# Retention products from rounded operands in three passes, and the last k tiles of the HGRN2 output as two units

## The chip, the cores and the metric

The kernel runs on one core of a Trainium2 chip. The metric is device time in microseconds (us) of one execution; three executions of the kernel before are shown, and one execution was profiled. Engines are named as in the profile: PE is TensorE (matmuls), PEld its weight loads, DVE is VectorE, ACT ScalarE, POOL GpSimd (also written Pool), SP SyncE, which only issues DMAs here.

## The reference, cut to what matters

A stack of layers over 512 tokens of width 1024, with 16 meta tokens ahead of them (528 columns): forgetting attention and a gated FFN, HGRN2 and a second FFN, then a hybrid layer of retention and stick-breaking attention with a third FFN. The change touches the output projection of HGRN2 and the retention.

```python
# HGRN2, at its end: heads normalised and gated, then a 1024x1024 projection, added to h
o = rms_norm(o, o_gain).reshape(B, L, D) * jax.nn.sigmoid(g)
h = h + o @ w_out
# retention, four heads of 256 (q, k) and 512 (v): written by chunks in the reference, it equals
scores = (q @ k.T) * decay          # decay: 0 above the diagonal, gamma**(t - s) below
y = scores @ v                      # then a group norm, a gate and an output projection
```

## The kernel before, in words

Activations lie transposed, features on the 128 partitions and tokens along the free dimension: h, xh and xl are [128, 8, 528], one row of 528 columns per 128 features (a k tile). Every dense projection works with operands split in two: xh is x rounded to fp32r, xl the rest; wh and wl likewise for a weight tile. A product is then three fp32r passes, wh by xh, wh by xl, wl by xh. pe_group (L413 on) writes these out for one column tile of the result; 528 columns are two matmuls of 264 (line 445), and where a phase is "narrow" they are one of 512 (line 441).

Weights come in *units*: up to 128 rows x 128 columns x 8 k tiles. SP loads a unit into one of four raw slots (sp_unit, DMA at L389), ACT rounds it into wh (act_hi, L404), DVE subtracts to get wl (dve_lo, L408). There are two slots of wh and wl, so the split of unit u waits until PE has done unit u - 2 (semaphore mm_done). A Phase object numbers units and PSUM groups of a stage. Every engine runs its own program in order, with semaphores between them; split_ahead(eng, f, ph, i, uj) splits the unit that follows unit uj.

**HGRN2 output.** y has 8 k tiles, one per head. In the last head's turn (phase PH_HGL) PE already does the first 6 k tiles (HG_EARLY) of all 8 column tiles, the groups "early(m)", and DVE adds each to h (L2057). The last head's result then passes PE's sum of squares (L895), ACT's rsqrt (hgrn_rsqrt, L501 and L503), DVE's hgrn_out (L2019 to L2023), ACT's yh and DVE's yl (hgrn_lo, L2029), which sets y_ready. Phase PH_HGOUT then does k tiles 6 and 7: eight units of 128 columns with 2 k tiles each, 12 matmuls of 264 columns per column tile. Its residual on ACT and DVE does per column tile: the split of the next unit, DVE's add to h (dve_add_h, L516), ACT's xh and square (act_x, L463 and L471), DVE's xl (dve_x, L475). POOL adds up the squares (pool_ssq, L486), and PE sums them over partitions behind the first group of the next phase, PH_UP1, the FFN (pe_sum, L496). PH_UP1's first group takes xh and xl row by row as x_ready says.

**Retention.** ret(i) runs for four heads: three in a loop and the last one unrolled. Its order on PE: group(0) to group(2) of projections, transposes of v's four full token tiles into banks 4 to 7 (L991), group(3), transposes of v's last 16 tokens into bank 7 (L996), group(4), the products of decayed scores and values (L1003), then group(5), group(6) and so on. ACT copies the transposed v out of PSUM to r_vt (L1145); r_s is the scores times the decay table (DVE, L2151). The products are plain fp32: per e of 4 blocks of 128 value features and per j of 5 token tiles, with 512, 400, 272, 144 and 16 columns. r_y is their result, copied by ACT; POOL and PE then take means. DVE's part is a loop over seven units: split(uj), then take(uj), which moves a projection group out of PSUM.

The stick-breaking attention later sums with rounded operands of the same shapes: tri_r and one_r against s_sh and s_sl (L1045).

## Time and profile before

| | us |
|---|---|
| median of three runs | 2936.13 |
| lowest and highest of them | 2931.22, 2941.09 |
| the profiled execution, its own time | 2934.11 |
| its span, first to last instruction | 2932.4 |

The page gives busy time and share of the span per engine; in a row of windows the clock is the granted TensorE clock as a share of full speed, 2.4 GHz. Timelines list instructions in order of time, merged where neighbours are alike: start, duration, engine, line, operation, tiles (out<-in), partitions x elements, count, and in brackets the idle time before it with what ended it. Matmuls are pipelined, so the durations of neighbours overlap, and their pace is read from their starts.

### The profile page before, as it was taken

The numbers are of one execution on the slowest core, as the hardware profiler recorded it, in microseconds if no ns is written. First come the engines' busy times: TensorE is split into PE (matmuls) and PEld (weight loads), VectorE is DVE, ScalarE is ACT, GpSimd is POOL, SyncE is SP. The second block draws the span as 40 slices with busy tenths as digits, with TensorE's granted clock in tenths as the row PEclk, the third lists the DMA queues.
The fourth block names the chain that finished last, engine by engine and source line by source line (L and its number), as shares of the span: only waits on it lengthen the run. The fifth ranks groups of instructions, "written<-read, shape, count | busy, mean of one in ns | idle before, by whom it ended". The sixth has DMA issues, their size and how long they took to land.

```text
span 2932.4 us, 46554 instructions
## 1 busy us (share of the span) xinstructions
PE 2839.7 (97%) x17851; PEld 2501.2 (85%) x17851; DVE 1501.4 (51%) x2168; ACT 1120.2 (38%) x1795; POOL 210.7 (7%) x177
## 2 busy tenths in 40 slices
PE   7999899999989999799999999999999999799998
PEld 7889799999989999799888888787888778588886
DVE  6767755553367775555533355364433335544422
ACT  4444443332245553433322223223344453422232
POOL 1000010000122220100001001001000000200000
PEclk9999999999999999899999999999999999899999
DMA  4222122323321111233233232332211112233322
GB/s 122 63 72 72 44 87 86 93 85 93 88 88 54 50 49 39 85 93 93 83 99 102 71 97 64 89 89 58 81 49 50 50 43 87 64 93 94 96 87 75
DMA packets 419559, 225.63 MB, mean 77 GB/s; under 512 B 7589, under 2 KB 416422, under 8 KB 419350
## 3 DMA queue, kind: packets, MB, share of 16 engines
q1 hardware_dynamic: 416438, 211.45, 24.9%
q0 software_dynamic: 2256, 10.32, 1.1%
q10 hardware_dynamic: 784, 2.75, 0.3%
q8 instruction: 55, 0.90, 0.1%
q14 instruction: 26, 0.21, 0.0%
HBM read 222.36 MB, written 2.13 MB: 77 GB/s over the span
## 4 chain that ended last, share of the span: by engine, by line
PE 63%; DVE 5%; issue 2%; ACT 1%; POOL 0%; DVEq 0%; ACTq 0%; POOLq 0%
PE ps L441 34%; PE ps L445 17%; PE ps L1045 2%; PE ps L861 2%; PE ps L1003 1%; PE ps L1066 1%; PE ps L1034 1%; PE ps L970 1%; DVE wl L408 1%; PE ps L906 1%; PE ps L1038 0%; DVE h L526 0%; DVE rl L2188 0%; DVE xl L475 0%; PE ps L895 0%
## 5 line engine op out<-in xcount | busy, mean ns | idle before, releaser
L408 DVE TENSOR_TENSOR wl<-raw,wh 128x1024 fp32r<-128x1024 f32 (+4 forms) x429 | 518.5, 1209 | 400.5 <-ACT wh L404 397.0
L404 ACT ACTIVATE wh<-raw 128x1024 fp32r<-128x1024 f32 (+4 forms) x429 | 428.4, 999 | 729.2 <-PE ps L441 395.1
L445 PE MATMUL ps<-xh,wh 128*128 128x264 f32 x2736 | 569.7, 289 | 13.4 <-DVE xl L475 6.0
L445 PE MATMUL ps<-xl,wh 128*128 128x264 f32 x2736 | 557.9, 285 | 0.0
L445 PE MATMUL ps<-xh,wl 128*128 128x264 f32 x2736 | 557.5, 285 | 0.0
L445 PEld LDWEIGHTS ps<-xh,wh 128*128 128x128 f32 x2736 | 428.4, 189 | 24.1 <-issue 6.1
L445 PEld LDWEIGHTS ps<-xl,wh 128*128 128x128 f32 x2736 | 425.6, 189 | 0.0
L445 PEld LDWEIGHTS ps<-xh,wl 128*128 128x128 f32 x2736 | 424.4, 189 | 0.0
L441 PE MATMUL ps<-xh,wh 128*128 128x512 f32 x976 | 392.2, 402 | 17.9 <-DVE xl L475 14.1
L441 PE MATMUL ps<-xl,wh 128*128 128x512 f32 x976 | 388.5, 398 | 0.0
L441 PE MATMUL ps<-xh,wl 128*128 128x512 f32 x976 | 386.1, 396 | 0.0
L441 PEld LDWEIGHTS ps<-xh,wh 128*128 128x128 f32 x976 | 184.5, 189 | 67.1 <-DVE xl L475 13.4
L441 PEld LDWEIGHTS ps<-xh,wl 128*128 128x128 f32 x976 | 185.2, 190 | 42.2
L441 PEld LDWEIGHTS ps<-xl,wh 128*128 128x128 f32 x976 | 184.7, 189 | 41.4 <-issue 1.4
L441 PE MATMUL ps<-hidh,wh 128*128 128x512 f32 x352 | 138.8, 394 | 0.4 <-DVE wl L408 0.4
L441 PE MATMUL ps<-hidh,wl 128*128 128x512 f32 x352 | 138.9, 395 | 0.0
L441 PE MATMUL ps<-hidl,wh 128*128 128x512 f32 x352 | 138.1, 392 | 0.0
L1729 DVE TENSOR_TENSOR pre<-ps,rstd 128x528 f32<-128x528 f32 (+1 forms) x66 | 46.4, 702 | 168.7 <-PE ps L445 110.4
L1729 DVE TENSOR_TENSOR t<-ps,rstd 128x512 f32<-128x512 f32 (+1 forms) x66 | 46.0, 697 | 145.7 <-PE ps L441 103.9
L486 POOL TENSOR_TENSOR ssq<-ssq,sq 128x528 f32<-128x528 f32 (+1 forms) x56 | 81.9, 1462 | 394.8 <-ACT sq L471 290.2
L1729 DVE TENSOR_TENSOR rt<-ps,rstd 128x512 f32<-128x512 f32 (+1 forms) x53 | 36.9, 697 | 141.7 <-PE ps L441 101.9
L488 POOL COPY ssq<-sq 128x528 f32<-128x528 f32 (+1 forms) x8 | 6.6, 826 | 1389.2 <-ACT sq L471 1130.5
(319 smaller groups left out, 4039.5 us busy)
## 6 DMA issues: line engine op xcount, KB each, us to landing
raw<-in_w_in SPq DMA_DIRECT2D x88, 512.0 KB, 4.0
raw<-in_ffn_w_gate SPq DMA_DIRECT2D x44, 512.0 KB, 3.8
raw<-in_ffn_w_up SPq DMA_DIRECT2D x44, 512.0 KB, 3.9
raw<-in_w_ffn_in SPq DMA_DIRECT2D x44, 512.0 KB, 3.8
raw<-in_fox_w_in SPq DMA_DIRECT2D x33, 512.0 KB, 4.1
raw<-in_hgrn_w_in SPq DMA_DIRECT2D x32, 512.0 KB, 4.0
raw<-in_ffn_w_down SPq DMA_DIRECT2D x32, 448.0 KB, 3.4
raw<-in_ffn_w_down SPq DMA_DIRECT2D x16, 512.0 KB, 3.6
```

Of the source, the lines that this page charges most:

```text
L404: nc.scalar.activation(wh[:, v % 2, 0:nk, :], raw[:, v % RAW_SLOTS, 0:nk, :], ACT.Copy).then_inc(s("w_hi"), 1)
L408: nc.vector.tensor_tensor(wl[:, v % 2, 0:nk, :], raw[:, v % RAW_SLOTS, 0:nk, :], wh[:, v % 2, 0:nk, :].bitcast(F32), ALU.subtract).then_in ...
L441: last = nc.tensor.matmul(ps[:, bank, 0:SEQ], w[:, slot, kk, :], x[:, k0 + k, META:L], start=first, stop=end_)
L445: last = nc.tensor.matmul(ps[:, bank + b, 0:HALF], w[:, slot, kk, :], x[:, k0 + k, b * HALF:(b + 1) * HALF], start=first, stop=end_)
L486: nc.gpsimd.tensor_tensor(ssq[:, t0:L], ssq[:, t0:L], sq[:, m % 2, t0:L], ALU.add).then_inc(s("sq_used"), 1)
L861: last = nc.tensor.matmul(ps[:, 2 + k % 2, P * c:P * (c + 1)], left[:, P * c:P * (c + 1)], right[:, P * c:P * (c + 1)], start=True, stop=True)
L906: last = nc.tensor.matmul(flat[:, at:at + TOK[j]], g_left[:, j * (j - 1) // 2 + c, :], g_f[:, P * j:P * j + TOK[j]], start=True, stop=True)
L970: last = nc.tensor.matmul(flat[0:TOK[j], at:at + SEQ - QFIRST[j]], rt[:, 2 + c, P * j:P * j + TOK[j]], rt[:, c, META + QFIRST[j]:L], start ...
L1003: last = nc.tensor.matmul(ps[:, 4 + e, QFIRST[j]:SEQ], r_vt[0:k, j, P * e:P * (e + 1)], r_s[0:k, QSTRIP[j]:QSTRIP[j] + SEQ - QFIRST[j]], s ...
L1034: nc.tensor.matmul(flat[:, QSTRIP[j]:QSTRIP[j] + SEQ - QFIRST[j]], s_k[lo:hi, P * j:P * j + P], s_q[lo:hi, QFIRST[j]:SEQ], start=(j < 3), ...
L1045: return nc.tensor.matmul(dst, w[:, :], src, start=False, stop=last, skip_group_check=True)
L1729: return V.tensor_tensor(shown(ph, gj, dst), out_of(ph, gj), shown(ph, gj, rstd[:, :]), ALU.mult)\
```

## The change

Retention: r_vt becomes r_vh (rounded by ACT's copy) and r_vl (DVE: PSUM less r_vh); r_s gets a rounded copy r_sh (ACT, three pieces R_RUNS) and a rest r_sl, written in place of r_s. Each product becomes three passes over all 128 partitions, with the rows beyond the 16 of the last tile set to zero. PE waits for r_lo (DVE) where it waited for r_vt_ready (ACT). r_vl shares its place with r_y and r_sum.

HGRN2 output: PH_HGOUT becomes two units, each one k tile of all 1024 columns, loaded as whole rows of the weights. Both sit in the two wh and wl slots while PE goes over the eight column tiles; late_mm tells DVE of each finished column tile, and mm_done frees the slots in the last one. The second unit's split stands ahead of hgrn_rsqrt and hgrn_out. ACT's squares run three column tiles behind; the split of the FFN's first unit stands at the last column tile.

The stick-breaking part drops a semaphore (sb_tables).

```diff
@@ -66,6 +66,7 @@
 N_QSTRIP = 1456
 QBANKS = ((0, 512), (512, 912), (1024, N_QSTRIP))
+R_RUNS = (0, QBANKS[1][1], P), (QSTRIP[2], QSTRIP[4], P), (QSTRIP[4], N_QSTRIP, TAIL)
@@ -99,7 +100,9 @@
 PH_HG = Phase(PH_HGP, HG_H - 1, K8, HG_BANKS)
 PH_HGL = Phase(PH_HG, 1, [[KT]] + [[HG_EARLY]] * KT, HG_BANKS)
-PH_HGOUT = Phase(PH_HGL, 2, [[KT - HG_EARLY]] * 4, (0, 2) if (PH_HGL.g0 + PH_HGL.gpi) % 2 else (2, 0))
+
+PH_HGOUT = Phase(PH_HGL, 1, [[KT]] * (KT - HG_EARLY), (0, 2) if (PH_HGL.g0 + PH_HGL.gpi) % 2 else (2, 0))
+PH_HGOUT.gpi = KT
 HG_OFF, HG_OFF_TAILS = (0, 512, 384), 768
@@ -284,11 +287,14 @@
     rh = a.take("rh", [P, KT // 2, L], F32R)
     rl = a.take("rl", [P, KT // 2, L], F32R)
-    r_vt = a.take("r_vt", [P, NTT, RET_DV])
-    r_s = a.take("r_s", [P, N_QSTRIP])
+    r_vh = a.take("r_vh", [P, NTT, RET_DV], F32R)
+    r_s, r_sl = (place(n, [P, N_QSTRIP], t, a.at)[0] for n, t in (("r_s", F32), ("r_sl", F32R)))
+    a.take("r_s_room", [P, N_QSTRIP])
+    r_sh = a.take("r_sh", [P, N_QSTRIP], F32R)
     decay = a.take("decay", [P, N_QSTRIP])
     rotary = a.take("rotary", [P, 2, L])
     r_t = a.take("r_t", [P, 2, L])
+    r_vl = place("r_vl", [P, NTT, RET_DV], F32R, a.at)[0]
     r_y = a.take("r_y", [P, 4, SEQ])
     r_sum = a.take("r_sum", [P, SEQ])
@@ -622,8 +628,9 @@
         for m in range(KT):
             sp_unit(sp, PH_HGL, 0, 1 + m, f(0, P * m))
-        f = cols(dram["hgrn_w_out"][0], 0, 4 * P, HG_EARLY, KT - HG_EARLY)
-        stream(PH_HGOUT, lambda i, uj: f(i, P * uj))
+        for uj in range(PH_HGOUT.upi):
+            k = HG_EARLY + uj
+            sp_unit(sp, PH_HGOUT, 0, uj, dram["hgrn_w_out"][0][P * k:P * (k + 1), :].rearrange("p (m n) -> p m n", n=P))
         up(PH_UP1, dram["ffn_w_gate"][1], dram["ffn_w_up"][1])
         down(PH_DOWN1, dram["ffn_w_down"][1])
@@ -956,9 +963,22 @@
         loop(pe, HG_H - 1, hgrn, 1)
         hgrn(HG_H - 1, True)
-        for i in range(2):
-            for gj in range(4):
-                pe_group(pe, PH_HGOUT, i, gj, yh, yl, ("y_ready", KT + HG_EARLY) if i + gj == 0 else None, HG_EARLY)
+        for m in range(KT):
+            bank = PH_HGOUT.banks[(PH_HGOUT.g0 + m) % 2]
+            pe.wait_ge(s("psum_free"), PH_HGOUT.g0 + m + 1)
+            for uj in range(PH_HGOUT.upi):
+                k, slot = HG_EARLY + uj, (PH_HGOUT.u0 + uj) % 2
+                if m == 0:
+                    pe.wait_ge(s("w_split"), unit(PH_HGOUT, 0, uj) + RAW_SLOTS + 1)
+                    pe.wait_ge(s("y_ready"), KT + k + 1)
+                for n, (w, y) in enumerate(((wh, yh), (wh, yl), (wl, yh))):
+                    for b in range(2):
+                        last = nc.tensor.matmul(ps[:, bank + b, 0:HALF], w[:, slot, m, :], y[:, k, b * HALF:(b + 1) * HALF],
+                                                start=(uj + n == 0), stop=(uj + 1 == PH_HGOUT.upi and n == 2))
+                if m == KT - 1:
+                    last.then_inc(s("mm_done"), 1)
+            if m < KT - 1:
+                last.then_inc(s("late_mm"), 1)
         feed_forward(1, PH_UP1, PH_DOWN1, 3, 3)
@@ -991,17 +1011,18 @@
             last.then_inc(s("r_vt_mm"), 1)
             group(3)
-            pe.wait_ge(s("r_vt_ready"), 2 * i + 1)
+            pe.wait_ge(s("r_lo"), 3 * i + 2)
             for e in range(4):
                 last = nc.tensor.transpose(ps[0:TAIL, 7, P * e:P * (e + 1)], rt[:, 4 + e, SEQ:L], ident)
             last.then_inc(s("r_vt_mm"), 1)
             group(4)
-            pe.wait_ge(s("r_vt_ready"), 2 * i + 2)
+            pe.wait_ge(s("r_lo"), 3 * i + 3)
             for e in range(4):
                 for j in range(NTT):
-                    k = TOK[j]
-                    last = nc.tensor.matmul(ps[:, 4 + e, QFIRST[j]:SEQ], r_vt[0:k, j, P * e:P * (e + 1)],
-                                            r_s[0:k, QSTRIP[j]:QSTRIP[j] + SEQ - QFIRST[j]], start=(j == 0), stop=(j == NFULL))
+                    for n, (v, sc) in enumerate(((r_vh, r_sh), (r_vh, r_sl), (r_vl, r_sh))):
+                        last = nc.tensor.matmul(ps[:, 4 + e, QFIRST[j]:SEQ], v[:, j, P * e:P * (e + 1)],
+                                                sc[:, QSTRIP[j]:QSTRIP[j] + SEQ - QFIRST[j]],
+                                                start=(j + n == 0), stop=(j == NFULL and n == 2))
             last.then_inc(s("r_y_mm"), 1)
             group(5)
@@ -1026,7 +1047,6 @@
             pe_group(pe, PH_SBP, 0, gj, xh, xl)
         pe.wait_ge(s("psum_free"), evacuated(PH_SBP, 0, 1))
-        pe.wait_ge(s("sb_tables"), 4)
         def sb_z(b):
@@ -1442,12 +1462,21 @@
             hgrn_square(i)
             split(8)
+            split_ahead(act, act_hi, PH_HGOUT, 0, 0)
             hgrn_rsqrt(i)
             hgrn_hi(i)
         hgrn(0)
         loop(act, HG_H - 1, hgrn, 1)
         hgrn(HG_H - 1, True)
-        residual(PH_HGOUT, 3, ROW_FFN + KT)
+        for m in range(KT):
+            if m == KT - 1:
+                split_ahead(act, act_hi, PH_HGOUT, 0, 1)
+            act.wait_ge(s("psum_free"), evacuated(PH_HGOUT, 0, m))
+            copy(xh[:, m, :], h[:, m, :], scale=col(gains, m + ROW_FFN + KT)).then_inc(s("xh_ready"), 1)
+            if m >= 3:
+                act_square(act, 3, m - 3, m - 3, h[:, m - 3, :])
+        for m in range(KT - 3, KT):
+            act_square(act, 3, m, m, h[:, m, :])
         up(1, PH_UP1, 3)
         residual(PH_DOWN1, 4, ROW_MIXPRE)
@@ -1474,14 +1503,18 @@
             split(0)
             split(1)
+            act.wait_ge(s("r_s_ready"), i + 2)
+            for c0, c1, k in R_RUNS:
+                last_ = copy(r_sh[0:k, c0:c1], r_s[0:k, c0:c1])
+            last_.then_inc(s("r_hi"), 1)
             split(2)
             gate(2)
             act.wait_ge(s("r_vt_mm"), 2 * i + 1)
-            copy(r_vt[:, 0:NFULL, :], ps[:, 4:8, :]).then_inc(s("r_vt_ready"), 1)
+            copy(r_vh[:, 0:NFULL, :], ps[:, 4:8, :]).then_inc(s("r_hi"), 1)
             split(3)
             gate(3)
             act.wait_ge(s("r_vt_mm"), 2 * i + 2)
-            copy(r_vt[0:TAIL, NFULL, :], ps[0:TAIL, 7, :]).then_inc(s("r_vt_ready"), 1)
+            copy(r_vh[0:TAIL, NFULL, :], ps[0:TAIL, 7, :]).then_inc(s("r_hi"), 1)
             split(4)
             gate(4)
@@ -1519,10 +1552,10 @@
         tables_for(act, "ln_exp")
-        copy(ident_r[:, :], ident).then_inc(s("sb_tables"), 1)
+        copy(ident_r[:, :], ident)
...
@@ -2114,12 +2147,22 @@
             hgrn_tail(i)
             early(7)
+            split_ahead(dve, dve_lo, PH_HGOUT, 0, 0)
             hgrn_out(i)
             hgrn_lo(i)
         hgrn(0)
         loop(dve, HG_H - 1, hgrn, 1)
         hgrn(HG_H - 1, True)
-        residual(PH_HGOUT, 3, ROW_FFN + KT)
+        for m in range(KT):
+            if m < KT - 1:
+                dve.wait_ge(s("late_mm"), m + 1)
+            else:
+                dve.wait_ge(s("mm_done"), group_end(PH_HGOUT, 0, PH_HGOUT.upi - 1))
+            V.tensor_tensor(two(h[:, m, :]), two(h[:, m, :]), out_of(PH_HGOUT, m), ALU.add).then_inc(s("psum_free"), 1)
+            if m:
+                dve_x(dve, 3, m - 1, ROW_FFN + KT)
+        split_ahead(dve, dve_lo, PH_HGOUT, 0, 1)
+        dve_x(dve, 3, KT - 1, ROW_FFN + KT)
         up(1, PH_UP1, 3)
         own(V.tensor_copy(h[:, :, 0:META], meta2[:, :, :]))
@@ -2162,7 +2205,21 @@
             for uj in range(7):
                 split(uj)
+                if uj == 3:
+                    dve.wait_ge(s("r_hi"), 3 * i + 2)
+                    V.tensor_tensor(r_vl[:, 0:NFULL, :], ps[:, 4:8, :], r_vh[:, 0:NFULL, :].bitcast(F32), ALU.subtract)\
+                        .then_inc(s("r_lo"), 1)
+                if uj == 4:
+                    dve.wait_ge(s("r_hi"), 3 * i + 3)
+                    V.tensor_tensor(r_vl[0:TAIL, NFULL, :], ps[0:TAIL, 7, :], r_vh[0:TAIL, NFULL, :].bitcast(F32),
+                                    ALU.subtract).then_inc(s("r_lo"), 1)
                 take(uj)
+                if uj == 1:
+                    V.memset(r_vl[:, NFULL, :].bitcast(F32), 0.0)
+                    dve.wait_ge(s("r_hi"), 3 * i + 1)
+                    for c0, c1, k in R_RUNS:
+                        last_ = V.tensor_tensor(r_sl[0:k, c0:c1], r_s[0:k, c0:c1], r_sh[0:k, c0:c1].bitcast(F32), ALU.subtract)
+                    last_.then_inc(s("r_lo"), 1)
             dve.wait_ge(s("r_mu_mm"), i + 1)
             for e in range(4):
@@ -2203,6 +2260,9 @@
                 if m == 4 and not last:
                     decayed(i + 1)
+        own(V.memset(r_vh[:, NFULL, :].bitcast(F32), 0.0))
+        for t in (r_sh, r_sl):
+            own(V.memset(t[:, QSTRIP[4]:N_QSTRIP].bitcast(F32), 0.0))
         dve.sem_inc(s("r_rot_add"), 1)
         for uj, (what, part) in enumerate(RET_NEXT):
             split_ahead(dve, dve_lo, PH_RETP, 0, uj)
```

## Rows read from the trace of the kernel before

**Rows 1.** The page: busy us, share of the span and instructions by engine.
```profile
PE 2839.7 (97%) x17851; PEld 2501.2 (85%) x17851; DVE 1501.4 (51%) x2168; ACT 1120.2 (38%) x1795; POOL 210.7 (7%) x177
```

**Rows 2.** Windows: length, busy us (instructions) of five engines, clock, DMA share, GB/s.
```profile
1172.42:1208.64 36.22, 19.88 (x98) 17.86 (x97) 22.55 (x28) 14.60 (x25) 9.62 (x7) 0.72 0.24 69
1177.50:1186.60 9.10, 7.30 (x30) 6.72 (x30) 5.10 (x7) 3.15 (x6) 2.25 (x2) 0.50 0.11 31
...
1196.90:1206.95 10.05, 7.02 (x30) 6.15 (x28) 6.47 (x8) 5.07 (x9) 3.92 (x3) 0.50 0.54 155
```

**Rows 3.** Timeline of PE, HGRN2 output to the FFN's first product.
```profile
1177.53 0.81 PE L445 MATMUL ps<-yh,wh 128*128 128x264 f32 x2 [4.03 <-DVE yl L2029]
...
1205.77 0.64 PE L445 MATMUL ps<-yl,wh 128*128 128x264 f32 x2
1206.21 0.64 PE L445 MATMUL ps<-yh,wl 128*128 128x264 f32 x2
1208.64 0.48 PE L445 MATMUL ps<-xh,wh 128*128 128x264 f32 x2 [1.79 <-issue]
```

**Rows 4.** The chain that ended last: start, length, what, count.
```profile
1154.14 4.41 PE ps L445 x36
```

**Rows 5.** PE's waits from 1172 to 1222: for whom, us, times, longest.
```profile
PE ps L445 <- DVE wl L408: 10.5, 6, 3.1
PE ps L445 <- DVE yl L2029: 4.0, 1, 4.0
PE ps L445 <- issue: 1.8, 1, 1.8
```

**Rows 6.** Timeline of DVE in the HGRN2 output.
```profile
1177.39 0.42 DVE L408 TENSOR_TENSOR wl<-raw,wh 128x256 fp32r<-128x256 f32 x1
...
1185.36 1.51 DVE L408 TENSOR_TENSOR wl<-raw,wh 128x256 fp32r<-128x256 f32 x1
...
1205.53 0.77 DVE L475 SCALAR_TENSOR_TENSOR xl<-h,gains,xh  x1 [1.19 <-ACT xh L463]
1206.88 1.66 DVE L408 TENSOR_TENSOR wl<-raw,wh 128x1024 fp32r<-128x1024 f32 x1 [0.59 <-ACT wh L404]
1208.46 0.69 DVE L516 TENSOR_TENSOR h<-h,ps 128x528 f32 x1
```

**Rows 7.** Timeline of PE in the first retention head.
```profile
1652.84 0.60 PE L996 MATMUL ps<-square,rt 128*16 128x128 f32 x4
...
1658.84 10.97 PE L1003 MATMUL ps<-r_s,r_vt 128*128 128x512 f32 x40
1669.74 0.50 PE L441 MATMUL ps<-xh,wh 128*128 128x512 f32 x1
```

**Rows 8.** Timelines of ACT and DVE in the first retention head.
```profile
1640.13 1.06 ACT L404 ACTIVATE wh<-raw 128x1024 fp32r<-128x1024 f32 x1 [4.81 <-PE ps L445]
...
1645.71 0.69 DVE L1729 TENSOR_TENSOR rt<-ps,rstd 128x512 f32<-128x512 f32 x1 [3.26 <-PE ps L441]
...
1647.45 1.88 ACT L1145 ACTIVATE r_vt<-ps 128x2048 f32<-128x2048 f32 x1 [0.39 <-PE ps L991]
...
1650.31 1.23 DVE L408 TENSOR_TENSOR wl<-raw,wh 128x1024 fp32r<-128x1024 f32 x1 [3.91 <-ACT wh L404]
```

**Rows 9.** Windows after another pause of PE.
```profile
342.00:343.00 1.00, 0.48 (x3) 0.51 (x3) 0.97 (x2) 0.11 (x1) 0.00 (x0) 0.50 0.00 0
...
347.00:348.00 1.00, 1.00 (x8) 0.95 (x8) 0.96 (x3) 0.36 (x1) 0.00 (x0) 1.00 0.00 0
```

**Rows 10.** Timeline near the start: xl and POOL's additions beside each other.
```profile
16.39 12.25 DVE L475 SCALAR_TENSOR_TENSOR xl<-h,gains,xh 128x528 fp32r<-128x528 f32 x8
...
17.79 12.03 POOL L486 TENSOR_TENSOR ssq<-ssq,sq 128x528 f32<-128x528 f32 x7 [0.15 <-POOL ssq L488]
```

**Rows 11.** Timeline of PE in stick-breaking: sums of rounded operands.
```profile
2096.95 1.28 PE L1045 MATMUL ps<-s_sh,one_r 128*128 128x400 f32 x10
2098.09 1.36 PE L1045 MATMUL ps<-s_sl,one_r 128*128 128x400 f32 x10
```

More of the change, by code:

```diff
@@ L1521, in _ @@
         tables_for(act, "ln_exp")
-        copy(ident_r[:, :], ident).then_inc(s("sb_tables"), 1)
-        copy(later_r[:, :], neg_tri, scale=1e30).then_inc(s("sb_tables"), 1)
-        copy(tri_r[:, :], neg_tri).then_inc(s("sb_tables"), 1)
-        copy(one_r[:, :], neg_one).then_inc(s("sb_tables"), 1)
+        copy(ident_r[:, :], ident)
+        copy(later_r[:, :], neg_tri, scale=1e30)
+        copy(tri_r[:, :], neg_tri)
+        copy(one_r[:, :], neg_one)
         plain(PH_SBP)
```

## The prediction

> **What bounds the kernel now.** I read the page first: PE is busy for 97% of the span [rows 1], so a gain must come either from PE work that gets shorter or from the few places where PE stands still. The change touches two such places, so I read the waits of PE, then its timeline, in each, and last the timelines of the engines that feed it.
>
> The HGRN2 output stage is the one place of the two where PE is not the bound. From its first product to the first product of the next FFN it takes 1208.64 - 1172.42 = 36.22 us, of which PE is busy 19.88 [rows 2, 3]. Its 96 products need far less: 36 products of this shape took 4.41 us where nothing stopped them, 0.1225 each [rows 4], so 11.8 us. The waits are 4.0 for the last row of y, 10.5 for six splits of weights (wl) and 1.8 of issue [rows 5]. The rest is the clock: it was granted at half (1.2 GHz) in two stretches [rows 2]; a pair of products then starts every 1206.21 - 1205.77 = 0.44 us [rows 3] where 2 x 0.1225 = 0.245 is the full rate. It fell first in the pause of 4.03 before the last row of y [rows 3]. The splits are late because each of the eight units is only 12 products long, and DVE does for each of them a split, an add and an xl; and a split of 256 columns, 0.42 alone, takes 1.51 where it meets one of Pool's additions [rows 6].
>
> The retention products are a PE block: 40 matrix instructions in 10.97 us per head, from 1658.84 to the next group at 1669.74, so 10.9, in four heads; PE waits for nothing before it [rows 7].
>
> **Part 1, HGRN2 output.** Both units (k tiles 6 and 7 of all eight column tiles) are now split before the last row of y exists, so the six wl waits inside the stage go. The two 128x1024 splits in front of it: the first replaces one of the same size. The second waits for the last early group, on ACT just ahead of the rsqrt that leads to the last row of y. It costs the chain at most ACT's half of it, 1.06 [rows 8], and at least nothing, as the rsqrt has to wait for PE's sum of squares in any case; that sum starts at the same moment, so I take a value near the low end, 0.2. The DVE half lies beside the rsqrt. The wait for y stays, so PE resumes at 1177.7 instead of 1177.53 [rows 3]. What it resumes with is the clock at half. Where PE worked on without a pause after an earlier fall, the clock was half from 342.5 and full at 347, after some 4.5 us [rows 9]; I take 5 (bounds 3.5 and 7). In 5.0 us PE does 5.0 / 0.44 = 11.4 pairs of the remaining 45; the other 33.6 x 0.245 = 8.2 at full rate: 1190.9 if nothing else binds.
>
> Now DVE: per column tile it adds (0.69) and makes xl of the tile before (0.77) [rows 6], 1.46 against PE's 12 x 0.1225 = 1.47, so it just keeps up. But the squares now start at tile 3, so Pool's eight additions run one behind the other beside these xl. Where xl and Pool's additions ran against each other before, seven additions took 12.03 us, 1.72 each, and eight xl 12.25 [rows 10]. With 1.72 per tile from tile 4 on, PE's last product ends near 1191.4, and DVE is one step behind.
>
> What is late next is the entry to the FFN. Both weight slots belong to the stage until its last column tile, so the split of the first FFN unit can only be made at the end. Before, it lay ahead of the last add; in the new order DVE does the rest of xl 5, then add 7, xl 6, the split, and last xl 7; ACT has its half only after xh 6 and a square. From 1191.4: about 0.95 + 0.7 + 1.1 + 1.66 [rows 6], with 0.1 for each of the hand-overs, 4.8 to 5.1: PE starts the FFN at about 1196.5, in place of 1208.64. Bounds: 1194.7 if Pool never holds DVE, 1199.5 if it always does. That pause of 5.1 is longer than the one in which the clock fell before (4.03 [rows 3]), so I count half clock for 5 us of the FFN, which costs 5 x (1 - 0.245 / 0.44) = 2.2. Before, the FFN began at full clock. Sum: 1208.64 - 1196.5 = 12.1 gained, 2.2 given back: **9.9 us**, bounds 5.5 and 13.5. The loads (two of 4 KB rows in place of eight) are issued earlier and lie under the early groups; if that cover were gone a landing of 4 us would be seen once.
>
> **Part 2, retention.** A head's products go from 20 fp32 (two hardware passes each) to 60 of rounded operands. By the Sb sums, whose operands are rounded in the same way, ten products of 400, 2 x 272, 3 x 144 and 4 x 16 columns took 2098.09 - 2096.95 = 1.14 us [rows 11]. The widths of the new block are 512, 400, 272, 144 and 16. Wide ones go at about 2.16 columns per ns (264 in 0.1225 [rows 4]): 0.235, 0.185, 0.126; what is left of the 1.14 after 400 and 2 x 272 is 0.70 for the seven narrow ones, 0.10 each. So one e block is 3 x (0.235 + 0.185 + 0.126 + 0.10 + 0.10) = 2.24, a head 8.95, against 10.9: 1.95 gained. Bounds: narrow ones at 0.125 give 1.35, at 0.08 they give 2.4.
> The Trainium skill, page "FP8 and Floating Point Precision", section "TensorE Precision Notes", counts a true FP32 product as four passes; three in place of four would make the block 0.75 x 10.9 = 8.2 and the gain 2.7. The rows put the narrow products above that, so I stay with 1.95.
>
> The price is a new wait. The transposes of the tail write bank 7, which the rest r_vl must have been read from first, so PE waits for DVE at r_lo where it waited for ACT's copy. Order on DVE: split(3) starts at 1650.31 and takes 1.23 [rows 8], so r_vl starts at 1651.55. Its 128x2048 from PSUM: ACT's copy of the same tile took 1.88, and two 128x1024 subtractions would take 2.46 [rows 8]; I take 2.3. It ends at 1653.85; PE began those transposes at 1652.84 [rows 7]. With the hand-over that is a stall of **1.1 us**, bounds 0.7 and 1.6. Behind the waiting PE instruction lies group(4); behind r_vl on DVE lie take(3) and, by it, ACT's silu, tail copy and split(4), each 1.5 later, but all are wanted only by group(5) or at the end of group(4), 5.6 later. The tail's rest is done some 1.3 before group(4) ends: nothing. r_sh on ACT (1344 columns, about 1.7) lies in a gap of ACT of 4.81, and r_sl with the memset on DVE (about 2.4) in one of 3.26 that DVE spends waiting for group(2) [rows 8]; if that cover were gone it would be 2.4 a head. After the block everything depends on r_y_mm and moves with it. Net 1.95 - 1.1 = 0.85 a head, **3.4 us** in four; bounds 1 lost and 7 gained.
>
> The three memsets ahead of the retention lie beside its first group (cover gone: under 1 us, once), and the dropped Sb wait on four copies that end long before costs and brings nothing.
>
> **Sum.** 9.9 + 3.4 = 13.3. The profiled execution took 2934.11 for a span of 2932.4; 2934.1 - 13.3 = 2920.8, so 2921. The median of the three runs, 2936.13, lies 2.0 above the profiled one, within their own scatter of 2931 to 2941; I add nothing for it.
>
> **The rivals.**
> A: DVE, held by Pool at every xl and at the split, becomes the bound of the stage. For it: the splits that fell into Pool's additions already took their full length on top [rows 6]. Against it: the 1.72 of [rows 10]. Then a tile takes 1.47 (Pool) + 0.77 = 2.24 from tile 4 on, the FFN starts at 1199.5, and with a pause of 7 to 8 the half clock lasts some 8 us of it (3.6): 9.1 - 3.6 = 5.5 gained, with retention 8.9: 2925.
> The Trainium skill's page "SBUF — State Buffer", section "Who interferes with whom", says just this: a VectorE instruction with two SBUF inputs and a GpSimd one that reads SBUF exclude each other for the whole instruction. The 1.66 agrees with it; the 1.72 lies between.
> B: retention brings nothing, because narrow products cost more than 0.10 or the stall is at 1.6 and more: 9.9 alone, 2924.
> C: the clock holds at the entry to the FFN, since Pool hardly holds DVE, and the stall is at its low end: 13.5 + 5, 2916.
> D, slower than before: the new wait at r_lo turns into a pause that takes the clock. It would have to last as long as the 4.03 after which the rows show half clock; with 4.5 of pause and 2.2 for the clock, against 1.95, each head loses 4.7, 19 in all, less 9.9: 2943. It decides from about 3.5 us of pause, that is r_vl at twice the price of two 128x1024 subtractions; nothing in [rows 8] shows DVE that slow on PSUM.
> E: the change doesn't do what it says would be PE still waiting for wl inside the HGRN2 output; the order of the code excludes it but for the first FFN unit.
>
> **How the numbers follow.** Forecast 0.52, A 0.18, B 0.12, C 0.12, D 0.06. The predicted time is the forecast's, 2921. Range 2910 to 2931: from C with its bounds, less 5, to A and B with 6 more for a clock that returns later than I count; D is left out. About 0.3% (8.8 us) is what a measurement of this kernel can tell from no change. Faster by more: most of the forecast (0.46), C (0.12), and some half of A and B (0.15), 0.73. Slower: most of D, 0.04. The rest, 0.23, is the same.
>
> **What would show it.** In the trace after: no wait on wl between the HGRN2 output's first and last product; one wait of 4 for yl as before; a pause of about 5 ahead of the FFN's first product, with half clock behind it; the FFN's first product 12 us earlier than 1208.64; retention products in about 9.0 per head; a PE wait of about 1.1 on r_vl ahead of the tail's transposes, four times. It would be wrong if that wait is missing or above 2, if the products take over 10, or if the FFN starts after 1200.

## The result, and the profile after

The changed kernel takes 2921.25 us (median of five runs, 2919.62 to 2923.85), the kernel before in the same comparison 2935.37; the ratio is 0.9953, 95% interval 0.9939 to 0.9968. The profiled execution took 2923.85 for a span of 2922.1, so the span is 10.3 shorter than that of before. The medians lie 14.1 apart: single executions of one kernel differ by several us.

The page of the changed kernel, busy time by engine, answers to [rows 1]: 6.9 us less on PE, 16.6 more on DVE.

```profile
PE 2832.8 (97%) x17931; PEld 2508.3 (86%) x17931; DVE 1518.0 (52%) x2189; ACT 1124.1 (38%) x1801; POOL 211.9 (7%) x177
```

To see where the 10.3 came from I follow marks on PE's timeline. First the kernel before: the sum of squares in the FFN, the sum in the retention's projection, its second group, the first head's scores, and the first and the last z of stick-breaking (its products of lnt and s_k).

```profile
1214.57 1.05 PE L496 MATMUL ps<-ssq,square 128*128 128x264 f32 x4
...
1587.98 1.05 PE L496 MATMUL ps<-ssq,square 128*128 128x264 f32 x4
...
1592.01 0.47 PE L441 MATMUL ps<-xh,wh 128*128 128x512 f32 x1 [2.98 <-DVE wl L408]
...
1623.01 5.12 PE L970 MATMUL ps<-rt 128*128 128x512 f32 x20
...
2086.13 2.62 PE L1034 MATMUL ps<-lnt,s_k 64*128 64x512 f32 x10
...
2407.81 2.62 PE L1034 MATMUL ps<-lnt,s_k 64*128 64x512 f32 x10
```

The same timeline of the changed kernel, with the HGRN2 output ahead of it, which answers to [rows 3], and the first head's products, which answer to [rows 7]. In the brackets, issue stands for a wait for which the profile names no releaser; the one at 1196.30 ends with DVE's split of the FFN's first unit, shown further down.

```profile
1177.87 0.78 PE L976 MATMUL ps<-yh,wh 128*128 128x264 f32 x2 [4.24 <-DVE yl L2062]
...
1183.29 0.45 PE L976 MATMUL ps<-yh,wh 128*128 128x264 f32 x2
...
1191.17 0.40 PE L976 MATMUL ps<-yh,wl 128*128 128x264 f32 x2
1196.30 0.78 PE L451 MATMUL ps<-xh,wh 128*128 128x264 f32 x2 [4.72 <-issue]
...
1200.39 0.44 PE L451 MATMUL ps<-xh,wh 128*128 128x264 f32 x2
...
1204.08 1.05 PE L502 MATMUL ps<-ssq,square 128*128 128x264 f32 x4
...
1577.49 1.05 PE L502 MATMUL ps<-ssq,square 128*128 128x264 f32 x4
1582.46 0.52 PE L447 MATMUL ps<-xh,wh 128*128 128x512 f32 x1 [3.92 <-DVE wl L414]
...
1613.45 5.12 PE L990 MATMUL ps<-rt 128*128 128x512 f32 x20
...
1644.23 0.60 PE L1016 MATMUL ps<-square,rt 128*16 128x128 f32 x4 [0.80 <-DVE r_vl L2210]
...
1650.26 0.39 PE L1023 MATMUL ps<-r_sh,r_vh 128*128 128x512 f32 x1
...
1650.95 0.34 PE L1023 MATMUL ps<-r_sh,r_vh 128*128 128x400 f32 x1
...
1651.89 0.23 PE L1023 MATMUL ps<-r_sh,r_vh 128*128 128x144 f32 x1
...
1652.48 0.48 PE L1023 MATMUL ps<-r_sh,r_vh 128*128 128x512 f32 x1
1652.80 0.39 PE L1023 MATMUL ps<-r_sl,r_vh 128*128 128x512 f32 x1
...
1659.40 0.47 PE L447 MATMUL ps<-xh,wh 128*128 128x512 f32 x1
...
2073.27 2.63 PE L1054 MATMUL ps<-lnt,s_k 64*128 64x512 f32 x10
...
2396.51 2.62 PE L1054 MATMUL ps<-lnt,s_k 64*128 64x512 f32 x10
```

Read down the two. At the FFN's sum the changed kernel is 10.49 ahead and keeps it to the projection's sum. At the first scores it is 9.56 ahead: 0.93 was lost where PE waits 3.92 in place of 2.98. Over the heads it gains again, to 12.86 at the first z. At the last z it is 11.30 ahead, so 1.56 went inside stick-breaking, which the change does not touch, and another 1.0 went behind it. The six wl waits of [rows 5] are gone; the wait for y stays. In the heads PE waits for nothing new but r_vl, by its waits from 1640 to 2070 four times:

```profile
PE ps L1016 <- DVE r_vl L2210: 3.2, 4, 0.8
```

The product behind the wait for y starts at 1177.53 and 1177.87 here, but over the twelve traces of the next section between 1175.10 and 1181.00, so a distance from the span's start is good to a few us only. The experiments therefore count from mark to mark.

### The profile page after: what moved, and what is told of

Its sections match the earlier page's. It is cut to its first block, busy times and chain, and to the rows that moved or that the text cites. A ratio compares the mean times of both kernels' runs of the same rounds, so it can differ in the third digit from the quotient of the medians.

```text
span 2922.1 us, 46610 instructions
## 1 busy us (share of the span) xinstructions
PE 2832.8 (97%) x17931; PEld 2508.3 (86%) x17931; DVE 1518.0 (52%) x2189; ACT 1124.1 (38%) x1801; POOL 211.9 (7%) x177
## 4 chain that ended last, share of the span: by engine, by line
PE 62%; DVE 5%; issue 3%; ACT 1%; POOL 0%; DVEq 0%; ACTq 0%; POOLq 0%
PE ps L447 34%; PE ps L451 17%; PE ps L1065 2%; PE ps L868 2%; PE ps L1086 1%; PE ps L1054 1%; PE ps L1023 1%; PE ps L990 1%; DVE wl L414 1%; PE ps L913 1%; PE ps L976 0%; PE ps L1058 0%; DVE xl L481 0%; DVE r_vl L2210 0%; DVE rl L2245 0%
## 5 line engine op out<-in xcount | busy, mean ns | idle before, releaser
L414 DVE TENSOR_TENSOR wl<-raw,wh 128x1024 fp32r<-128x1024 f32 (+3 forms) x423 | 511.5, 1209 | 400.0 <-ACT wh L410 396.3
L410 ACT ACTIVATE wh<-raw 128x1024 fp32r<-128x1024 f32 (+3 forms) x423 | 426.1, 1007 | 727.3 <-PE ps L447 395.6
```

Of the source, the lines that this page charges most:

```text
L410: nc.scalar.activation(wh[:, v % 2, 0:nk, :], raw[:, v % RAW_SLOTS, 0:nk, :], ACT.Copy).then_inc(s("w_hi"), 1)
L414: nc.vector.tensor_tensor(wl[:, v % 2, 0:nk, :], raw[:, v % RAW_SLOTS, 0:nk, :], wh[:, v % 2, 0:nk, :].bitcast(F32), ALU.subtract).then_in ...
```

## The experiments

Each trace is reduced to four distances between such marks: from the first product after the wait for y to the FFN's sum (y-sum); from the projection's sum to the first scores (sum-scores); a head's period, a third of the distance from the first head's product block to the fourth's; and from the first z to the last (z-z). Ratios are to the kernel before run beside them.

| kernel | y-sum | sum-scores | head | z-z | median us | ratio, 95% |
|---|---|---|---|---|---|---|
| before | 37.04 | 35.03 | 112.44 | 321.68 | | |
| after | 26.21 | 35.96 | 111.65 | 323.24 | 2921.25 | 0.9953 (0.9939 to 0.9968) |
| after_again | 25.58 | 35.98 | 111.67 | 323.24 | 2922.22 | 0.9956 (0.9942 to 0.9969) |
| e1_hgrn_only | 25.87 | 33.48 | 112.46 | 321.68 | 2924.88 | 0.9964 (0.9950 to 0.9978) |
| e2_ret_only | 37.04 | 35.98 | 111.67 | 323.23 | 2931.51 | 0.9988 (0.9979 to 0.9997) |
| e3_tail_bank | 25.58 | 36.03 | 110.62 | 321.68 | 2919.56 | 0.9942 (0.9929 to 0.9956) |
| e4_memsets_later | 26.38 | 35.04 | 111.67 | 323.24 | 2922.11 | 0.9949 (0.9931 to 0.9966) |
| e5_squares_last | 27.54 | 35.98 | 111.67 | 321.68 | 2929.29 | one run |
| e6_split_first | 24.55 | 37.02 | 111.67 | 321.69 | 2921.49 | 0.9956 (0.9943 to 0.9970) |
| e7_rest_twice | 25.59 | 35.99 | 114.91 | 323.23 | 2934.15 | 0.9997 (0.9988 to 1.0007) |
| e9_zero_later | 25.53 | 32.28 | 111.69 | 323.22 | 2917.97 | 0.9943 (0.9929 to 0.9957) |
| e8_all_three | 23.94 | 32.64 | 110.65 | 321.68 | 2912.08 | 0.9923 (0.9909 to 0.9936) |

**Each part alone.** The first experiment is the changed kernel with the retention as it was, the second with the HGRN2 output as it was.

```diff
-            pe.wait_ge(s("r_lo"), 3 * i + 2)
+            pe.wait_ge(s("r_vt_ready"), 2 * i + 1)
...
-                    for n, (v, sc) in enumerate(((r_vh, r_sh), (r_vh, r_sl), (r_vl, r_sh))):
...
+                    k = TOK[j]
```

> The kernel before with the HGRN2 part of the change alone. My theory: the two parts add, and this one brings the 10.5 us by which the sum of PE's second FFN group moves between the two traces (1214.57 to 1204.08); in the retention nothing changes, its head period stays at 112.46 us. Span 10 to 11 us shorter than before, ratio near 0.9964. Rival 1, that the HGRN2 part gives its gain back at a later wait (a load, the clock), so that retention carries the result: span shorter by less than 7, ratio over 0.9975. Rival 2, that HGRN2 carries the whole result and retention nothing: 12 us or more, ratio under 0.9959.

```diff
-PH_HGOUT = Phase(PH_HGL, 1, [[KT]] * (KT - HG_EARLY), (0, 2) if (PH_HGL.g0 + PH_HGL.gpi) % 2 else (2, 0))
-PH_HGOUT.gpi = KT
+PH_HGOUT = Phase(PH_HGL, 2, [[KT - HG_EARLY]] * 4, (0, 2) if (PH_HGL.g0 + PH_HGL.gpi) % 2 else (2, 0))
```

> The kernel before with the retention part of the change alone. My theory: head period 112.46 to 111.64 us, 0.82 in each of four heads, so 3.3 gained, less 0.9 for the three memsets ahead of the retention, which make PE wait 3.9 in place of 3.0 for the weight rest of its second group: 2.4 us net, ratio near 0.9992. The products run from 10.9 to 9.1 us per head, and PE waits 0.8 for r_vl ahead of the tail's transposes. Rival 1, that the memsets cost nothing by themselves and the 0.9 was lost to the HGRN2 part (a later clock, other loads): PE's wait there is 3.0 and the gain 3.3. Rival 2, that the products' gain is eaten by the stall: head period within 0.2 of 112.46, span the same or longer.

The shares add up within their intervals: 0.36% (10.6 us of 2935) and 0.12% (3.5) against 0.47% and 0.44% for the whole. Head and y-sum change only with their own part. In the second, PE's wait for wl in the projection is 3.92 without any HGRN2 edit, and 2.98 in the first, so the 0.93 belongs to the retention's memsets. In the first, sum-scores is 33.48, shorter than before, although the wait is the same; timeline of PE, and a window (behind the five engines stand the clock, the DMA share and GB/s):

```profile
1583.10 0.47 PE L443 MATMUL ps<-xh,wh 128*128 128x512 f32 x1 [2.98 <-DVE wl L410]
```

```profile
1582.40:1586.00 3.60, 2.90 (x13) 2.39 (x14) 1.21 (x3) 0.08 (x1) 0.00 (x0) 1.00 0.94 330
```

The clock held here after 2.98 us of waiting; after the same 2.98 it fell in the kernel before and in e4. That is 1.55 us that no edit at this place accounts for.

**The stall at r_lo, taken away and made longer.** The tail's transposes go to bank 3, so that they need not wait for r_vl to be read from bank 7:

```diff
-            pe.wait_ge(s("r_lo"), 3 * i + 2)
             for e in range(4):
-                last = nc.tensor.transpose(ps[0:TAIL, 7, P * e:P * (e + 1)], rt[:, 4 + e, SEQ:L], ident)
+                last = nc.tensor.transpose(ps[0:TAIL, 3, P * e:P * (e + 1)], rt[:, 4 + e, SEQ:L], ident)
```

> The changed kernel with the transposes of the tail written to PSUM bank 3 instead of bank 7, so that they no longer wait for the rest r_vl to be read from bank 7. My theory: the 0.8 us that PE waits in each head ahead of these transposes is the whole price of the new rests, and nothing else becomes late: PE waits for r_vl nowhere, head period 111.64 to about 110.85, span 3.2 us shorter than that of the changed kernel (2922.1 to about 2919), ratio to before near 0.994. Rival, that the wait only moves: the products behind the next group then wait for the tail's rest, or the group behind the transposes waits for its weights, and the head period stays within 0.2 of 111.64.

Timeline of PE in e3, the transposes that had waited:

```profile
1639.90 0.60 PE L1015 MATMUL ps<-square,rt 128*16 128x128 f32 x4
```

PE no longer waits for r_vl, and the period falls by 1.03, not 0.80. Most of the difference lies at the wait itself: the tail's transposes start 8.28 after those of the full tiles with the wait and 7.33 without it, 0.95. The named 0.80 counts from the end of the product before, which lasts 0.39, while without a wait the next one starts 0.23 after it; so 0.16 of overlap is lost as well. Nothing else became late.

```diff
                     dve.wait_ge(s("r_hi"), 3 * i + 2)
+                    V.tensor_tensor(rl[:, 0:4, META:L], ps[:, 4:8, :], r_vh[:, 0:NFULL, :].bitcast(F32), ALU.subtract)
```

> The changed kernel with a second subtraction of r_vl's size ahead of r_vl on DVE (into rl, where nobody reads it), so that the new wait ahead of the tail's transposes gets longer by 2.28 us. My theory: PE waits 0.8 + 2.2 = 3.0 us there in each head, the clock falls behind it in at least some heads (a wait of 3.0 or 3.9 took it at the projection in some runs), so a head's period grows from 111.64 to 113.9 without the fall of the clock and to about 115.6 with it; in four heads 9 to 16 us: the time is 2930 to 2937 and the change would be worth nothing. Rival, my prediction's case D as written: it takes a wait of 3.5 to 4 before the clock falls, so the period is 113.9 in every head. Second rival, that other waits hide part of it (PE is held there by something else too): period under 113.

The changed kernel's gain is gone: 0.9997. Timeline of PE in the first and the second head, and windows behind the wait in the second and the third:

```profile
1644.70 0.60 PE L1016 MATMUL ps<-square,rt 128*16 128x128 f32 x4 [2.99 <-DVE r_vl L2211]
...
1760.08 0.60 PE L1016 MATMUL ps<-square,rt 128*16 128x128 f32 x4 [3.00 <-DVE r_vl L2211]
```

```profile
1760.00:1763.00 3.00, 2.92 (x15) 2.41 (x16) 0.88 (x3) 2.06 (x3) 0.00 (x0) 1.00 0.00 0
1874.50:1877.50 3.00, 3.00 (x9) 2.31 (x8) 0.88 (x2) 2.06 (x3) 0.00 (x0) 0.50 0.00 0
```

The same wait of 3.0 left the clock alone in the second head and took it in the other three. From one block of products to the next it is 113.86 from the first head to the second, but 115.43 and 115.44 after that: 2.2 for the wait, 1.6 for the clock. So the clock falls at this place already behind waits of 3.0, not from 3.5 to 4 as in case D of my prediction. With them the kernel is as fast as before and not yet slower.

**The zeroing ahead of the projection's split.**

```diff
-        own(V.memset(r_vh[:, NFULL, :].bitcast(F32), 0.0))
-        for t in (r_sh, r_sl):
-            own(V.memset(t[:, QSTRIP[4]:N_QSTRIP].bitcast(F32), 0.0))
         dve.sem_inc(s("r_rot_add"), 1)
         for uj, (what, part) in enumerate(RET_NEXT):
             split_ahead(dve, dve_lo, PH_RETP, 0, uj)
             if uj == 0:
+                own(V.memset(r_vh[:, NFULL, :].bitcast(F32), 0.0))
...
```

> The changed kernel with the three memsets of the retention (r_vh, r_sh, r_sl) moved behind DVE's split of the projection's second unit. My theory: they stand between Pool's zeroing of yr, for which DVE waits, and that split, and nothing covers them; PE's wait for the weight rest there falls from 3.92 to about 3.0 us, 0.9 gained. Rival, that the split is bound by something else (Pool's memory traffic, the load of the unit): the wait stays at 3.7 to 3.9 and nothing is gained.

Timeline of PE in e4:

```profile
1584.82 0.47 PE L447 MATMUL ps<-xh,wh 128*128 128x512 f32 x1 [2.98 <-DVE wl L414]
```

The wait is 2.98 again and sum-scores 35.04: 0.92 gained, as expected. The kernel's time can't show so little. In e9 the wait for Pool and rt's two memsets go to the same place, ahead of those three:

```diff
-        dve.wait_ge(s("yr_zero"), 1)
-        V.memset(rt[:, 0:2, 0:META], 0.0)
-        own(V.memset(rt[:, 8:12, 0:META], 0.0))
...
             if uj == 0:
+                dve.wait_ge(s("yr_zero"), 1)
```

> The changed kernel with all zeroing ahead of the retention's rotations (rt's two, for which DVE first waits for Pool's zeroing of yr, and the three of r_vh, r_sh, r_sl) moved behind DVE's split of the projection's second unit. My theory: DVE's wait for Pool is what makes the split late, so PE's wait for the weight rest there falls from 3.92 us to under 0.5, and the clock, which falls to half at that place for 1.7 us worth of work, holds: 3.5 to 5.5 us gained between the sum of the projection (1577.49) and the first head's scores (1613.45), 35.96 to about 31. Rival, that the wait moves: the split starts earlier but the unit's load or ACT's half is late, or the rotations behind the zeroing become late and PE waits at the scores: under 1.5 us gained.

3.7 us gained, at the low end. PE's wait at this place is gone and the clock holds, but part of the wait moves: the next product of 264 columns waits for its weight rest, because on DVE a wait for the rotary table, whose load Pool issues behind its zeroing, stands ahead of that split. Timelines of PE and DVE:

```profile
1584.21 0.48 PE L451 MATMUL ps<-xh,wh 128*128 128x264 f32 x2 [1.77 <-DVE wl L414]
```

```profile
1582.24 0.69 DVE L1762 TENSOR_TENSOR rt<-ps,rstd 128x512 f32<-128x512 f32 x1 [2.99 <-DMA rotary<-in_t_rotary]
1582.85 1.22 DVE L414 TENSOR_TENSOR wl<-raw,wh 128x1024 fp32r<-128x1024 f32 x1
```

**The pause ahead of the FFN.** In e5 the squares come after the last column tile; in e6 the split of the FFN's first unit comes earlier.

```diff
-            if m >= 3:
-                act_square(act, 3, m - 3, m - 3, h[:, m - 3, :])
-        for m in range(KT - 3, KT):
+        for m in range(KT):
             act_square(act, 3, m, m, h[:, m, :])
```

> The changed kernel with all squares of the HGRN2 output's residual behind the last column tile, so that Pool adds nothing while DVE makes the rests xl. My theory: the rests that took 1.2 to 1.9 us (0.77 alone) took that because of Pool's additions; with Pool idle all take 0.77, DVE no longer falls behind, PE's pause ahead of the FFN shrinks from 4.7 to about 3.5, and PE pays it back at the sum of squares, for which it then waits. Rival, that a rest is slow for another reason (PE's own reads, ACT's writes): they stay at 1.2 to 1.9 and the FFN starts at the same distance from the wait for y, 18.4 us.

The changed kernel's DVE timeline first, where Pool's additions run from 1187.88 on:

```profile
1187.83 0.76 DVE L481 SCALAR_TENSOR_TENSOR xl<-h,gains,xh 128x528 fp32r<-128x528 f32 x1
...
1189.30 1.90 DVE L481 SCALAR_TENSOR_TENSOR xl<-h,gains,xh 128x528 fp32r<-128x528 f32 x1
...
1193.47 1.59 DVE L481 SCALAR_TENSOR_TENSOR xl<-h,gains,xh 128x528 fp32r<-128x528 f32 x1
1194.99 1.21 DVE L414 TENSOR_TENSOR wl<-raw,wh 128x1024 fp32r<-128x1024 f32 x1
```

In e5 DVE's rest of the tile in question, and on PE the FFN's first product and the sum:

```profile
1191.83 0.76 DVE L481 SCALAR_TENSOR_TENSOR xl<-h,gains,xh 128x528 fp32r<-128x528 f32 x1
```

```profile
1196.76 0.78 PE L451 MATMUL ps<-xh,wh 128*128 128x264 f32 x2 [2.65 <-issue]
...
1207.65 2.13 PE L502 MATMUL ps<-ssq,square 128*128 128x264 f32 x4 [3.36 <-POOL ssq L492]
```

With Pool idle the rests beside PE's products all take 0.76, and the FFN starts 16.65 after y's product in place of 18.43: the slow rests are Pool's doing. The pause is shorter than I expected (2.65, not 3.5). PE pays it back at the sum, for which it now waits 3.36: y-sum is 1.3 to 2.0 longer than in the two traces of the changed kernel, and the stretch from there to the projection's sum 2.9 longer (376.28 for 373.40), with half clock behind that wait.

```diff
-            if m == KT - 1:
+            if m == KT - 2:
                 split_ahead(act, act_hi, PH_HGOUT, 0, 1)
...
+                split_ahead(dve, dve_lo, PH_HGOUT, 0, 1)
                 dve.wait_ge(s("mm_done"), group_end(PH_HGOUT, 0, PH_HGOUT.upi - 1))
```

> The changed kernel with the split of the next FFN's first unit put earlier in both orders: ACT's half ahead of xh 6, DVE's half ahead of the add of column tile 7. My theory: the 4.7 us between the HGRN2 output's last product and the FFN's first one are the chain add 7, xl 6, split on DVE (ACT's half 1.2 after its wait), so with the split ahead the FFN's first product comes near 1193 in place of 1196.3, the pause falls from 4.7 to about 1.7, and the clock holds or falls only shortly: the sum of PE's second FFN group comes 3 to 5 us after-side earlier than 1204.08 as counted from the stage's wait for y. Rival, that DVE's work as a whole is the bound, not its order: the next product's xl then come later by as much, so the wait moves into the FFN's first group (on xl) and less than 1 us is gained.

Timelines of PE and DVE in e6:

```profile
1196.76 0.78 PE L451 MATMUL ps<-xh,wh 128*128 128x264 f32 x2 [2.57 <-issue]
```

```profile
1194.33 1.20 DVE L481 SCALAR_TENSOR_TENSOR xl<-h,gains,xh 128x528 fp32r<-128x528 f32 x1
1195.45 1.21 DVE L414 TENSOR_TENSOR wl<-raw,wh 128x1024 fp32r<-128x1024 f32 x1
```

The pause is 2.57, not the 1.7 expected, and the clock still falls behind it. y-sum is 24.55, 1.0 to 1.7 shorter than in the two traces of the changed kernel, not 3 to 5. The time shows no difference (and sum-scores is 1.06 longer here, because the half clock behind the wait of 3.92 lasted longer). I had overlooked that ACT's half needs a weight slot that PE frees only in its last column tile: it starts at 1193.55, with PE's last products at 1193.79, and takes 1.06. And DVE comes to its own half only at 1195.45, some 0.8 after ACT's is done, because a slow rest stands ahead of it; so the rival, DVE's work as a whole, is right in part.

**All three edits, beside the changed kernel.**

> The changed kernel with three edits together: the tail's transposes in bank 3, all zeroing of the retention behind the split of the projection's second unit, and the split of the FFN's first unit ahead of xh 6 and of the add of column tile 7. My theory: they lie at three places and add up. By the marks of their own traces they brought 1.0 us in each of four heads (111.64 to 110.63), 3.7 between the projection's sum and the first scores (35.96 to 32.28), and 1.7 from the wait for y to the FFN's sum (26.21 to 24.55): 9.4 us less than the changed kernel, about 2912, ratio to before near 0.992. Rival, that the changed kernel's time is set by spells of half clock that come back elsewhere, whatever the edits save: less than 4 us against the changed kernel of the same call.

> The changed kernel once more, beside the kernel with the three edits and on the same chip. My theory: the head period (111.64) and the distance from the wait for y to the FFN's sum (26.21) come out as in its first trace to 0.1 us, and what differs between the two traces is whole spells of half clock of about 1.7 us at places where PE does not wait. Rival: the marks themselves scatter by as much as the edits are said to bring (1 us a head, 1.7 at the FFN), and then these gains are not shown.

The kernel with the edits of e3, e6 and e9 takes 2912.08 against 2922.22 for the changed kernel beside it, 10.1 less, and is the fastest of all. By the marks, the heads and the products behind them bring 3.95 (first scores to first z, 455.86 in place of 459.81) and the zeroing 3.34. The edit at the FFN brings nothing in the end: y-sum is 1.6 shorter, as the clock holds behind a pause of 2.60, but now PE waits for Pool at the sum, half clock follows, and the stretch up to the projection's sum is 1.9 longer (375.31 for 373.40). Timeline of PE, and a window behind the sum:

```profile
1192.48 0.48 PE L451 MATMUL ps<-xh,wh 128*128 128x264 f32 x2 [2.60 <-issue]
...
1200.40 1.16 PE L502 MATMUL ps<-ssq,square 128*128 128x264 f32 x4 [1.84 <-POOL ssq L492]
```

```profile
1202.00:1205.00 3.00, 3.00 (x9) 2.35 (x8) 0.71 (x1) 2.94 (x4) 0.00 (x0) 0.50 0.59 175
```

Between these two traces the spans differ by 10.9. The edits account for 7.0 of it by the marks (3.95 and 3.34, less 0.3 at the FFN); 1.56 more is z-z, 1.7 lies ahead of the wait for y and 0.6 behind the last z, where no edit reaches. So the 9.4 that I expected came near the 10.1 in part by luck. The repeat of the changed kernel gives head, sum-scores and z-z to 0.02, but y-sum differs by 0.63, against my expectation of 0.1: the half clock at y's products and the one at the FFN both ended later in the first trace. Gains of that size at the FFN are not shown by one trace.

## Why the prediction came out, and where it did not

The time, 2921 predicted and 2921.25 measured, is closer than its terms, and so close by luck: 13.3 us of gain were forecast, the two profiled executions lie 10.3 apart and the medians 14.1.

**HGRN2 output.** 9.9 predicted; 10.49 between the two traces, 10.6 by the times in e1. Counted from y, the seven traces with this stage unedited gain 10.7 to 11.5, less 0.2 for the longer wait for y (4.23 or 4.24 for 4.03). So the term was some 1 us too small. The parts of this edit were not run apart; that the six waits for wl are gone is read from the trace. The steps: resume after y at 1177.7 (1177.87, which is luck, as y scatters by 6 us), last product at 1191.4 (1191.17), FFN's first product at 1196.5 (1196.30), half clock behind it for 5 us (1196.30 to 1200.39, 4.1). The term that was off most is this last one: 4.1 / 0.44 = 9.3 pairs at 0.195 too much are 1.8, not 2.2. Pool's additions stretched the rests as forecast, and e5 shows the cause; PE's products never waited for them, so case A, DVE as the bound, did not come. Case C, the clock holding, failed: it fell behind 4.72, and in e6 behind 2.57, though not behind 2.60 in e8. The Trainium skill, page "SBUF — State Buffer", section "Who interferes with whom", says that a VectorE instruction with two SBUF inputs contends with a GpSimd one that reads SBUF; 1.90 beside Pool and 0.76 without it agree in kind.

**The memsets: the step that failed.** I wrote that they "lie beside its first group" and that without that cover they would cost under 1 us. There is no cover. The page's averages don't show it; DVE's timeline of the changed kernel does:

```profile
1579.83 0.09 DVE L2172 MEMSET rt<- 128x32 f32 x1 [4.82 <-POOL yr L1690]
...
1580.16 0.48 DVE L2263 MEMSET r_vh<- 128x512 f32 x1 [0.17 <-DVE rt L2173]
...
1581.09 1.22 DVE L414 TENSOR_TENSOR wl<-raw,wh 128x1024 fp32r<-128x1024 f32 x1 [0.16 <-DVE r_sl L2265]
```

DVE has waited 4.82 for Pool's memset of yr, and PE stands waiting for the split behind it. So they lie between the two that wait, and cost 0.93; e4 gives 0.92 back. I took free time on DVE for cover, without looking at which side of the free time the new work stands.

**Retention heads.** 0.85 a head predicted, 0.79 measured (112.44 to 111.65). The stall was sized at 1.1: the waits show 0.80, its removal in e3 brings 1.03. What I counted as covered, r_sh on ACT and r_sl on DVE, was covered. The products were sized at 8.95; the block runs from 1650.26 to 1659.40, 9.14. The first e block took 2.22, as the sum of 2.24 has it; the others take 2.31, because the 512-wide product behind a row of narrow ones takes 0.32 to the next start (1652.48 to 1652.80) where the others take 0.23. That was not in my pricing. With the stall gone a head gains 1.82. The gain sits in the wide products, as the first e block of the kernel before shows beside [rows 7]:

```profile
1659.70 0.50 PE L1003 MATMUL ps<-r_s,r_vt 128*128 128x400 f32 x1
...
1660.83 0.41 PE L1003 MATMUL ps<-r_s,r_vt 128*128 128x144 f32 x2
...
1661.48 1.13 PE L1003 MATMUL ps<-r_s,r_vt 128*128 128x512 f32 x2
```

From 512 to 272 columns fp32 took 1.99 and the three passes take 1.63; at 144 and 16 it is 0.65 and 0.59, hardly less. The Trainium skill's page "FP8 and Floating Point Precision", section "TensorE Precision Notes", counts four passes for an FP32 product, by which three would have made the block 8.2, as an estimate. At 512 columns the trace agrees with that count: 0.86 as fp32, a quarter of which is 0.215, against 0.23 for a rounded pass (0.69 for three, 1650.26 to 1650.95). But the block shrinks to 9.14 and not by a quarter, because a rounded pass takes a little more than 0.215 and the narrow products hardly gain. Case B, that retention brings nothing, is refuted by e2; E by the trace, in which PE waits for no wl inside the HGRN2 output.

**Case D.** The mechanism is shown by e7. Where the clock falls was wrong: I put it at a pause of about 3.5 from the one at 4.03; at 3.0 it already fell in three heads of four. With 2.2 us more of wait in each head the change is worth nothing.

**The sum.** 10.49 - 0.93 + 3.30 = 12.86 at the first z, against 13.3. The span shows 10.3, because of 1.56 in stick-breaking and 1.0 behind it, which come and go between traces.

## What to carry to other kernels

Idle time of an engine covers new work only if the work can be done during its wait. Work that stands behind the wait delays all that follows: so put setup work behind the step that the bound engine is waiting for, never between a releaser and that step. When a rounding scheme adds a rest to a PSUM tile, give the next writer another bank; here that was worth 1.0 us a head. And compare small edits by distances between marks in the trace, since whole-kernel times here scatter by more than most of these edits bring.

## What was not expected of the hardware

The clock falls where PE does not stand still for long, and not in every run. Windows of 40 us in stick-breaking, the changed kernel and e3; in each PE is busy 39.67, and no wait of PE is longer than 0.33:

```profile
2200.00:2240.00 40.00, 39.67 (x226) 31.80 (x225) 13.83 (x21) 19.73 (x37) 0.00 (x0) 1.00 0.16 47
...
2300.00:2340.00 40.00, 39.67 (x228) 33.39 (x227) 11.94 (x18) 18.11 (x36) 0.00 (x0) 0.96 0.18 52
```

```profile
2300.00:2340.00 40.00, 39.67 (x238) 32.45 (x237) 13.57 (x20) 18.38 (x36) 0.00 (x0) 1.00 0.18 52
```

The repeat of the changed kernel has the 0.96 at 2200 to 2240 instead. One such spell costs 1.56 us: z-z is 321.68 or some 323.2 in all twelve traces, six of each, whatever the edit, and the six longer ones are those in which the clock falls once in this stretch. Behind the same waits of 2.98 to 3.00 the clock fell in five places and held in two; behind the pause ahead of the FFN it fell after 2.57 and held after 2.60. What decides it is not shown. The Trainium skill, page "TensorE: Matmul & The Clock Gate", section "Part 1: The HAM clock gate", says that the chip's watch on PE runs free of the kernel's start, so that one kernel can change its clock at different points from run to run; the two outcomes of one wait agree with that, and no run here sets the phase.
